# An earlier store of the residual stream, moved state inputs and Toeplitz matmuls ahead of the state matmuls in a two-layer diffusion backbone

### What does this kernel compute?

```
h = _pre(x, g[2], mod_lat, 1) @ w_in[l]
hc = _pre(xc, g[2], mod_ctx, 1) @ w_in[l]
y_ssm, yc_ssm = _s5_mixer(h[..., :D_SSM], hc[..., :D_SSM], ...)
y_f = _fnet(h[..., D_SSM:], w_fmix[l])
y = jnp.concatenate([y_ssm, y_f], axis=-1) @ w_out[l]
x = _post(x, y, g[3], mod_lat, 1, 1.0)
```

### What does the change do?

Five edits in one.

1. `spill_x` waits for the last residual adds of the norm behind the preceding block, in place of `h_lo`; at the program's start it waits for the transposed input. `h_lo` is waited for after the store, and by `gen_sync`.
2. `state_inputs(q)` and `take_inputs(q)` follow projection q+2 in place of q+3; the SP queue's loads are put in that order.
3. In the last layer each `tokens(n)` has a PSUM bank of its own, and its wait on `f_lo` is dropped.
4. `outputs(q)` runs all its Toeplitz matmuls first, and waits for the states only after that.
5. The splits of units 8 to 10 (the first of the output weights) stand ahead of `round_fourier(3)` on ScalarE and of `fourier_rest(3)` on VectorE.

```
-    for p, pre in zip(plan, pres):
+    for p, pre, N in zip(plan, pres, [None] + [p[2] for p in plan]):
         p[1].pre = pre
+        pre.after = N
...
     def gen_sync(sp, l, F):
         sp.wait_ge(x_spill, 16 * F.spill)
+        sp.wait_ge(h_lo, KC * F.pre.nth + KC)
...
-    def spill_x(pool, S):
+    def spill_x(pool, S, pre):
+        if pre.after:
+            wait_x(pool, pre.after, POOL_CHUNKS[-1])
+            wait_x(pool, pre.after, DVE_CHUNKS[-1])
+        else:
+            pool.wait_ge(s_xctx, KC)
+            pool.wait_ge(s_xlat, KC)
         pool.dma_start(x_d, xT[:].rearrange("p k t -> p (k t)")).then_inc(x_spill, 16)
         pool.wait_ge(x_spill, 16 * S.spill)
+        pool.wait_ge(h_lo, KC * pre.nth + KC)
...
-        pool.wait_ge(h_lo, KC * F.pre.nth + KC)
-        spill_x(pool, F)
+        spill_x(pool, F, F.pre)
...
         load_phases(1)
         load_chunks(0)
-        load_units(5, 6)
         load_chunks(1)
-        load_units(6, 7)
+        load_units(5, 7)
+        sp.wait_ge(b_ps, M.n0["b_ps"] + 1)
+        load_states(2)
         load_chunks(2)
         load_units(7, 8)
-        sp.wait_ge(b_ps, M.n0["b_ps"] + 1)
-        load_states(2)
         load_chunks(3)
...
-            if n >= 2:
+            if n >= 2 and not tok0:
                 pe.wait_ge(f_lo, M.n0["f_lo"] + n - 1)
-            bc, bl = token_banks(n)
+            bc, bl = token_banks(M, n)
...
         def outputs(q):
             pe.wait_ge(set_c[q], M.n0["set_c"] + 16 * (1 + T8))
-            pe.wait_ge(states, M.n0["states"] + q + 1)
-            pe.wait_ge(states_im, M.n0["states_im"] + q + 1)
...
                     nc.tensor.matmul(ps[:, banks[g2], cols], Tz[q][:, 2 * p + g2, :], UC[q][:, 2 * p + g2, c0:NCH],
-                                     start=True, stop=False)
+                                     start=p == 0, stop=False)
+            pe.wait_ge(states, M.n0["states"] + q + 1)
+            pe.wait_ge(states_im, M.n0["states_im"] + q + 1)
+            for p in range(QP):
+                cols = slice(p * NCH + c0, (p + 1) * NCH)
                 for d in range(2):
...
         for m in range(2, 8):
             proj(m)
-            if m >= 3 and m < 7:
-                state_inputs(m - 3)
+            if m >= 2 and m < 6:
+                state_inputs(m - 2)
...
-    def token_banks(n):
+    def token_banks(M, n):
+        if M.tok0:
+            return None, (4, 5, 6, 0)[n]
         return (0, 4) if n % 2 == 0 else (5, 6)
...
         for m in range(8):
             proj(m)
-            if m >= 3 and m < 7:
-                take_inputs(m - 3)
+            if m >= 2 and m < 6:
+                take_inputs(m - 2)
...
         take_y(2)
+        for i in range(8, 11):
+            split_hi(act, M.base + i)
         round_fourier(3)
         take_y(3)
-
-        act.wait_ge(y_ps, M.n0["y_ps"] + 2)
-        for i in range(8, 11):
-            split_hi(act, M.base + i)
...
-        for n in range(HC):
+        for n in range(HC - 1):
             fourier_rest(n)
         dve.wait_ge(y_ps, M.n0["y_ps"] + 3)
         for i in range(8, 11):
             split_lo(dve, M.base + i)
+        fourier_rest(HC - 1)
```

More of the change, by code:

```diff
@@ L1292, in mix_pool @@
         tt = nc.gpsimd.tensor_tensor
-        pool.wait_ge(h_lo, KC * pre.nth + KC)
-        spill_x(pool, M)
+        spill_x(pool, M, pre)
         for q in range(HC):
@@ L1407, in outputs @@
                             ins = nc.tensor.matmul(ps[:, banks[g2], cols], Ws[q][rows, a, t, :], part[rows, t, c0:NCH],
-                                                   start=False, stop=d == 1 and a == 1)
+                                                   start=False, stop=p == QP - 1 and d == 1 and a == 1)
             ins.then_inc(y_ps, 1)
@@ L1494, in output_banks, with token_ps @@
         return (1, 2) if q % 2 == 0 else (3, 7)
-    def token_ps(n, v):
-        bc, bl = token_banks(n)
+    def token_ps(M, n, v):
+        bc, bl = token_banks(M, n)
         return ps[:, bl, 0:SEQ] if v == LAT else ps[:, bc, 0:CTX]
@@ L1568, in round_fourier @@
             for t0, t1, v in token_segments(tok0):
-                ins = nc.scalar.activation(hH[:, HC + n, t0:t1], token_ps(n, v), ACT.Copy)
+                ins = nc.scalar.activation(hH[:, HC + n, t0:t1], token_ps(M, n, v), ACT.Copy)
             ins.then_inc(f_hi, 1)
@@ L1729, in fourier_rest @@
             for t0, t1, v in token_segments(tok0):
-                ins = tt(hL[:, HC + n, t0:t1], token_ps(n, v), hH[:, HC + n, t0:t1].bitcast(f32), ALU.subtract)
+                ins = tt(hL[:, HC + n, t0:t1], token_ps(M, n, v), hH[:, HC + n, t0:t1].bitcast(f32), ALU.subtract)
             ins.then_inc(f_lo, 1)
```

### What does the profiler show before the change?

How to read it: one execution, slowest core, us unless ns; L and a number is a source line. 1 busy time by engine, 2 the same in 40 slices (tenths; PEclk the granted TensorE clock), 3 DMA queues, 4 the chain that set the end, 5 groups by cost and what they waited for, 6 DMA issues and landing times.

```text
span 2897.9 us, 39508 instructions
## 1 busy us (share of the span) xinstructions
PE 2697.3 (93%) x16446; PEld 2509.3 (87%) x16446; DVE 1677.2 (58%) x2235; ACT 715.5 (25%) x977; POOL 820.0 (28%) x1292
## 2 busy tenths in 40 slices
PE   5799999998899889999999799999998879899997
PEld 4799999998778789999999699999997747588885
DVE  5767877865682576766655743343435673644444
ACT  4211211112323431121111321121212413322222
POOL 1247776642050200000000228667542040100001
PEclk9899999999999999999999899999999989899998
DMA  7544444442454134343441132222232454133331
GB/s 267 161 130 128 134 144 149 131 161 89 149 146 153 51 102 126 107 124 124 127 128 51 45 103 93 91 88 93 86 131 90 149 155 149 55 100 95 95 94 58
DMA packets 340458, 337.09 MB, mean 116 GB/s; under 512 B 52528, under 2 KB 311224, under 8 KB 336696
## 3 DMA queue, kind: packets, MB, share of 16 engines
q1 hardware_dynamic: 279224, 204.07, 24.1%
q10 hardware_dynamic: 51840, 77.07, 7.9%
q0 software_dynamic: 9216, 53.42, 5.0%
HBM read 290.02 MB, written 44.50 MB: 115 GB/s over the span
## 4 chain that ended last, share of the span: by engine, by line
PE 78%; DVE 13%; DMA 3%; ACT 2%; issue 2%; SPq 1%; POOL 0%; DVEq 0%; ACTq 0%; POOLq 0%
PE ps L453 70%; DVE adaW L540 3%; PE ps L581 2%; PE ps L1081 2%; PE ps L1407 1%; PE ps L1384 1%; ACT wH L438 1%; DMA adaW<-in_w_ada_dram 1%; DVE tmpN L1160 1%; DVE wL L445 1%; DVE rmsX L1169 1%; DVE zc L1717 1%; DVE xT L1041 1%; PE ps L1400 1%; DMA u_d<-UP 1%
## 5 line engine op out<-in xcount | busy, mean ns | idle before, releaser
L453 PE MATMUL ps<-hH,wH 128*128 128x384 f32 (+1 forms) x2928 | 1024.5, 350 | 72.8 <-DVE hL L1178 48.1
L453 PE MATMUL ps<-hL,wH 128*128 128x384 f32 (+1 forms) x2928 | 1016.5, 347 | 0.0
L453 PE MATMUL ps<-hH,wL 128*128 128x384 f32 (+1 forms) x2928 | 1015.9, 347 | 0.0
L445 DVE TENSOR_TENSOR wL<-raw,wH 128x1024 fp32r<-128x1024 f32 x300 | 392.7, 1322 | 523.9 <-ACT wH L438 523.5
L453 PEld LDWEIGHTS ps<-hH,wH 128*128 128x128 f32 x2928 | 559.1, 191 | 100.2 <-issue 72.0
L453 PEld LDWEIGHTS ps<-hL,wH 128*128 128x128 f32 x2928 | 559.2, 191 | 18.4
L453 PEld LDWEIGHTS ps<-hH,wL 128*128 128x128 f32 x2928 | 558.6, 191 | 18.8
L453 PE MATMUL ps<-midH,wH 128*128 128x384 f32 (+1 forms) x1232 | 427.1, 347 | 12.6 <-DVE wL L445 9.9
L453 PE MATMUL ps<-midL,wH 128*128 128x384 f32 (+1 forms) x1232 | 424.2, 344 | 0.0
L453 PE MATMUL ps<-midH,wL 128*128 128x384 f32 (+1 forms) x1232 | 424.2, 344 | 0.0
L438 ACT ACTIVATE wH<-raw 128x1024 fp32r<-128x1024 f32 x300 | 310.3, 1049 | 432.9 <-PE ps L453 399.3
(11 more groups left out here) (257 smaller groups left out, 2387.3 us busy)
## 6 DMA issues: line engine op xcount, KB each, us to landing
raw<-in_ffn_gu_dram SPq DMA_DIRECT2D x176, 512.0 KB, 3.9
adaW<-in_w_ada_dram ACTq DMA_DIRECT2D x40, 1536.0 KB, 7.0
raw<-in_ffn_down_dram SPq DMA_DIRECT2D x88, 512.0 KB, 3.7
x_d<-xT POOLq DMA_DIRECT2D x4, 3072.0 KB, 12.9
xT<-x_d POOLq DMA_DIRECT2D x4, 3072.0 KB, 10.9
W_d<-gW POOLq DMA_DIRECT2D x16, 512.0 KB, 4.0
VT_d<-gVT ACTq DMA_DIRECT2D x16, 512.0 KB, 3.0
raw<-in_w_in_dram SPq DMA_DIRECT2D x16, 512.0 KB, 4.5
```

What stands on the lines that cost most here:

```text
L445: nc.vector.tensor_tensor(wL[:, n % SPLIT_SLOTS, :], raw[:, n % RAW_SLOTS, :], wH[:, n % SPLIT_SLOTS, :].bitcast(f32), ALU.subtract).then_ ...
L453: ins = nc.tensor.matmul(dst, a, b, start=first and n == 0, stop=last and n == 3 * len(pairs) - 1)
```

### How long did it take before?

| | us |
|---|---|
| median of 3 runs | 2902.89 (2899.08 to 2906.68) |
| the profiled execution | 2899.84 |
| its span, first to last instruction | 2897.9 |
| PE busy | 2697.3 (93%) |
| DVE (VectorE) busy | 1677.2 (58%) |
| POOL busy | 820.0 (28%) |
| ACT (ScalarE) busy | 715.5 (25%) |

### What did the forecast say?

PE, busy 93% of the span, was taken as the bound, with its waits as the gain; terms summed to -31.5 us, 2899.84 to 2868.3, or 2871 against the median 3.05 higher; range 2857 to 2890.

### What happened to the run time?

Faster: a run takes 1.2% less time than it did.

| | us |
|---|---|
| the changed kernel, median of 4 runs | 2867.49 (2866.32 to 2869.18) |
| the kernel before on the same chip, median of 4 runs | 2904.78 (2899.08 to 2906.99) |
| ratio | 0.9875, 95% interval 0.9858 to 0.9892 |
| span of the profiled execution | 2864.4 (2897.9 before) |

The change is faster by 37 us; 2871 was forecast. In the profiled executions the span is 33.5 us shorter, against a sum of 31.5.

What follows compares the result with a forecast made beforehand.

Steps and rivals of the forecast that it cites:

- Edit 1, -8.0: First feed-forward block, layer 0: PE's fourth unit starts at 94.9, not 103.10; -8.0 us, bounds -9.3 and 0.
- Edit 2, +1.7: Layer 0's mixer: scans come later, PE's wait ahead of `tokens(2)` grows from 1.1 to 2.8 us; +1.7 us.
- Stays or gains a microsecond: Layer 1's mixer: with moved state inputs the scan chain stays or gains a microsecond, and nothing waits for it.
- Edit 3, -15.1 and -1.6: Layer 1's mixer: no wait ahead of `tokens(2)`, -15.1 us; the stage takes 7.0 instead of 8.6 us, -1.6.
- Edit 4, -3.6 and -3.0: `outputs` in both mixers: 12 trips between matmul kinds saved a layer; -3.6 us in layer 0, -3.0 in layer 1.
- Edit 5, -3.4 and 0: Wait of 3.9 us ahead of `fourier_half(0)` goes: -3.4 us in layer 0; comes back ahead of `gate(0)` in layer 1, 0.
- Behind `gate(0)`, +1.5: Layer 1's mixer: the longer wait ahead of `gate(0)` costs clock in the work behind it, +1.5 us.
- Rival 4: TensorE stays at 1.2 GHz behind the longer wait ahead of `gate(0)`; state halves take 39 us more, 2909; chance 0.02.
- Rival 3: Layer 1's gain comes back as a longer wait ahead of `gate(0)`; 18.2 us lost, 2889; chance 0.05.

Runs made afterwards that it cites:

- store_only: The kernel before with only the early store of `xT` added; ratio 0.9947 to the kernel before.
- shared_banks: The changed kernel with the own PSUM banks of `tokens(n)` in layer 1 undone and the wait on the remainder back; ratio 0.9926 to the kernel before.
- late_splits: The changed kernel with the splits of units 8 to 10 back behind `take_y(3)` and the last `fourier_rest`; ratio 0.9894 to the kernel before.
- the repeat: The changed kernel as it is, run once more; ratio 0.9865 to the kernel before.
- inputs_back: The changed kernel with state inputs and their loads back in the order of before; ratio 0.9866 to the kernel before.

### Why was the prediction right, and where it was not?

The forecast held because its largest terms were single waits with one cause each. By its own steps:

- **Edit 1, -8.0.** PE's start at 95.14 is right to 0.2 us. The term was too small: the slow clock behind the 9.26 us wait went as well (-2.6), which the prediction booked for `tokens(2)` and not here; 0.5 us came back as a wait for the first ride. That is about 10 us in all, beyond the term's bound of -9.3. It also put no term for the stores in the mixers; store_only shows scans that start 3.8 us earlier in layer 1, which edit 3 then hides.
- **Edit 2, +1.7.** Against the kernel before, PE's wait grew from 1.06 to 2.94 us, with VectorE idle ahead of unit 7's split: mechanism and size as forecast. The sum left out the clock: the wait costs 1.7 us more in `tokens(2)`. As the price of the edit itself +1.7 is too small, since undoing it gains 4.3 to 5.8 us: the early store alone had already ended the wait of 1.06 (store_only), so all of 2.94 us counts and not its growth. "Stays or gains a microsecond" in layer 1 holds against the kernel before (43.70 us, 44.48 before); against a kernel with the early store alone (40.73) the edit loses 3 us, without effect.
- **Edit 3, -15.1 and -1.6.** `tokens(2)` starts 18.96 us behind the start of `tokens(0)` in place of 34.18, so -15.2, and takes 1.7 less. Right, and shared_banks returns it.
- **Edit 4, -3.6 and -3.0.** Right: -4.1 and -3.4 (three quarters as in the windows above, the fourth 6.68 to 5.66 and 6.47 to 5.62).
- **Edit 5, -3.4 and 0.** In the changed kernel 3.9 us of wait and 2.2 of clock went and 1.76 came back, 4.4 in all; late_splits puts it at 2.6 to 4.0. In layer 1 zero, as said.
- **Behind `gate(0)`, +1.5.** Its products and the state halves took 40.99 us against 40.05: 0.9. Rival 4, the clock that stays down, is out.
- **Not in the sum:** 2.6 us more ahead of `gate(0)` from a longer reload, and 2.7 us less in the untouched second block of layer 0. Rival 3 is out: the distance is 25.65 us before and 24.75 to 28.27 in the kernels that don't hold the reload, so it does not grow with the gain.

So part of the closeness of the total is luck. By blocks of the two profiled executions: the first block gave -12.4 us (-8.0 forecast), mixer 0 -3.9 (-5.3), the second block -2.7 (0), mixer 1 -16.9 (-18.2), all the rest +2.4 (0). The errors go both ways, and some 1.7 us of the first block's gain and the whole of the second block's have no cause in the edits that these traces show; both lie within what these blocks vary from kernel to kernel.

What was wrong has two roots: every term was taken against the trace of before, while edit 1 had moved the base of edit 2, so their shares are wrong where their sum is nearly right; and the clock was counted behind some waits and not behind others.

### What carries over to other kernels?

The price of a wait on PE is read together with the stage behind it: here 9.26 us cost 2.6 more in clock and 2.94 us cost 1.7 more. Where several edits meet in one chain, work out the second against the trace that the first leaves. And a short store that others wait for should not be in flight with a large load that nobody needs yet: holding that load back gave another 8.7 us here (2864.27 to 2855.59).

### What did the runs show of the hardware?

**A small store lands with the large load beside it.** The last `y_d` store (256 KB, ScalarE's queue) was issued 0.4 us behind the reload (3 MB, POOL's queue). In the changed kernel it landed after 14.0 us beside a reload of 13.5, in the repeat after 12.3 beside 11.7, and without the reload after 3.4. In the repeat a read of 32 KB on the SP queue, issued 0.1 us behind the reload, took 11.8 us as well; the reads issued once the reload had landed took 1.7 to 1.9. The Trainium skill (DMA: Bandwidth & Descriptors, "Issuing engines are not separate DMA queues") says that transfers from all engines interleave on the same DMA engines; the runs agree that the queues don't shield each other. On one queue, POOL's, the ride ahead of the store lost nothing (11.3 against 11.7 us), while the weight loads on the SP queue, issued 1 to 3 us behind that store, took a median of 18.9 us in place of 11.8.

**The same waits don't always cost the same clock.** In the second block of layer 0 PE has two short waits, 1.03 and 0.53 us, in the changed kernel, and 1.02 and 0.52 in its repeat. Windows behind the second one, first execution and repeat:

```profile
1046.00:1055.00 9.00, 8.65 (x54) 8.68 (x55) 7.03 (x11) 1.80 (x2) 0.00 (x0) 1.00 0.37 118
```

```profile
1047.00:1056.00 9.00, 8.48 (x45) 8.19 (x44) 7.04 (x11) 1.79 (x2) 0.00 (x0) 0.81 0.35 118
```

One program, the same waits: 1.00 in one execution, 0.81 in the other. The second one's block is 2.4 us longer, of which 0.9 us were lost at its start. What decides about such short waits stays open, and whether they make the spread of the other blocks in the table is not shown.

At two places a wait of 2.8 to 2.9 us cost clock in every execution. Ahead of `tokens(2)` in layer 0 a wait of 2.79 to 2.94 us was followed by a stage of 10.4 us in all six executions that had it; behind 1.06 us (before) or none (inputs_back) the stage took 8.7. In layer 1 PE stands 2.82 to 2.93 us ahead of `tokens(0)` in all ten executions, and the stage then takes 8.6 us where `tokens(2)` without a wait takes 6.9. Windows of the first 4 us of the two, changed kernel:

```profile
2319.89:2323.89 4.00, 4.00 (x6) 1.70 (x7) 3.97 (x3) 0.00 (x0) 3.18 (x3) 0.57 0.00 0
```

```profile
2338.85:2342.85 4.00, 4.00 (x11) 1.84 (x10) 3.96 (x4) 1.51 (x2) 1.42 (x2) 1.00 1.06 296
```

No edit touches that wait. It ends 0.1 us behind the landing of `ctxCS`, the last of three loads that PE waits for there (2319.80; the one ahead of it lands at 2318.54). In the last layer no matmul reads `ctxCS`, so leaving that load out there should shorten the wait by about 1.3 us, an estimate from the two landings that no run tested.
